# The mixer of a hybrid recurrent, pooling and Fourier block: another order of work, gate products in quarters, pooling on another engine

### What is the reference?

```python
def rglru_direction(u, wa, ba, wx, bx, lam, h0, reverse):
    uh = u.reshape(B, N, 8, 64)                                   # 8 heads of 64 channels
    r  = sigmoid(einsum('bnhi,hij->bnhj', uh, wa) + ba)           # gate a
    ig = sigmoid(einsum('bnhi,hij->bnhj', uh, wx) + bx)           # gate x
    log_a = -8.0 * r * softplus(-lam)
    a, b = exp(log_a), sqrt(-expm1(2 * log_a)) * (ig * u)
    return scan(h[t] = a[t] * h[t-1] + b[t], from h0)             # forward, or reversed

def token_mixer(h, ...):
    z = h @ w_in                        # columns: 512 x | 512 g | 256 p | 256 f
    u = conv4(z_x)                      # centred convolution of width 4 along the tokens
    hf, hb = rglru_direction(u, forward), rglru_direction(u, backward)
    y_a = (hf + hb) * gelu(z_g)
    y_p = (box_mean_2d(z_p, w = 2, 4, 8, 16) - z_p) @ pool_w * pool_scale
    y_f = fft2(z_f).real @ fourier_w
    return concat(y_a, y_p, y_f) @ w_out
```

### What does the change do?

- Tile order: x0 x1 g0 x2 g1 x3 g2 g3 f0 f1. So x2 is now computed with plain fp32 products and g1 with split ones.
- Gate products: the weights of gate a and gate x of the two heads lie in the four 64x64 quarters of a tile. A DMA on GpSimd's queue makes `usw`, a copy of `u` with its two halves of 64 partitions exchanged. Four products of 64x64 give both gates of one part of the tokens. They are issued between half units of the projection.
- Convolution i+1 stands ahead of the scans of tile i on VectorE; the gelu and its product stand after the scans.
- Pooling is on VectorE ahead of the first convolution; GpSimd has none of it.
- The projection uses three PSUM banks (after the first four units), the gates four.
- The forward scan writes into `Q`, so that the next tile's first gate can be taken earlier.

```diff
-        bdg = at("bdg", [P, 4, NI, P], F32, o); o += 8192
+        gw = at("gw", [P, 2, NI, P], F32, o + 1024); o += 8192
...
-        COLT = [("p", 0), ("p", 1), ("x", 0), ("g", 0), ("x", 1), ("g", 1), ("x", 2), ("g", 2), ("x", 3), ("g", 3),
+        COLT = [("p", 0), ("p", 1), ("x", 0), ("x", 1), ("g", 0), ("x", 2), ("g", 1), ("x", 3), ("g", 2), ("g", 3),
...
-        GUNITS = [(i, d, g, q) for i in range(NI) for d in range(2) for g in (1, 0) for q in range(3)]
+        GUNITS = [(i, d, q) for i in range(NI) for d in range(2) for q in range(3)]
+        zbank = lambda u: bank[u if u < 4 else u % 3]
...
+            for i in range(NI):
+                pool.wait_ge(s_conv, i + 1)
+                for h in range(2):
+                    pool.dma_start(usw[64 * h:64 * h + 64, :], U[i % 2][64 - 64 * h:128 - 64 * h, :])\
+                        .then_inc(s_usw, 16)
...
-            def gates(i, d):
-                if d == 0:
+            def gates(i, d, q):
+                a, w = GPARTS[q]
+                n = GUNITS.index((i, d, q))
+                if n % 6 == 0:
                     pe.wait_ge(s_conv, i + 1)
-                for g in (1, 0):
-                    for q, (a, w) in enumerate(GPARTS):
-                        n = GUNITS.index((i, d, g, q))
-                        if n >= 3:
-                            pe.wait_ge(s_gu, n - 2)
-                        pe.matmul(bank[4 + n % 3][:, 0:w], bdg[:, 2 * d + g, i, :], U[i % 2][:, a:a + w],
-                                  start=True, stop=True).then_inc(s_g, 1)
+                    pe.wait_ge(s_usw, 32 * (i + 1))
+                if n >= 2:
+                    pe.wait_ge(s_gu, 2 * n - 2)
+                b_a, b_x = bank[3 + 2 * (n % 2)], bank[4 + 2 * (n % 2)]
+                lo, hi = slice(0, 64), slice(64, P)
+                pe.matmul(b_a[lo, 0:w], gw[lo, d, i, lo], U[i % 2][lo, a:a + w], start=True, stop=True)
+                pe.matmul(b_x[hi, 0:w], gw[hi, d, i, hi], U[i % 2][hi, a:a + w], start=True, stop=True)
+                pe.matmul(b_a[hi, 0:w], gw[lo, d, i, hi], usw[lo, a:a + w], start=True, stop=True)
+                pe.matmul(b_x[lo, 0:w], gw[hi, d, i, lo], usw[hi, a:a + w], start=True, stop=True).then_inc(s_g, 1)
...
+            first, second = range(0, 4), range(4, KD)
             late_mod(0)
             late_mod(1)
             z_unit(2, "c")
             unit_and_mods(2, 0, 2)
             unit_and_mods(2, 1, 4)
+            z_unit(3, "c")
+            unit_and_mods(3, 0, 6)
             pe.wait_ge(s_cswc, 1)
-            for i in range(NI):
-                if i == 1:
-                    unit_and_mods(4, 0, 10)
-                    unit_and_mods(4, 1, 12)
-                elif i:
-                    z_unit(2 * i + 2, 0)
-                    z_unit(2 * i + 2, 1)
-                if i == 0:
-                    unit_and_mods(3, 0, 6)
-                    unit_and_mods(3, 1, 8)
-                elif i == 1:
-                    unit_and_mods(5, 0, 14)
-                    z_unit(5, 1)
-                else:
-                    z_tile(2 * i + 3)
-                gates(i, 0)
-                if i < NI - 1:
-                    z_unit(2 * i + 4, "c")
-                else:
-                    z_unit(10, 0, range(0, 4))
-                gates(i, 1)
-            z_unit(10, 0, range(4, KD))
-            z_unit(10, 1)
+            gates(0, 0, 0)
+            gates(0, 0, 1)
+            z_unit(3, 1, first)
+            late_mod(8)
+            gates(0, 0, 2)
+            gates(0, 1, 0)
+            z_unit(3, 1, second)
+            late_mod(9)
+            gates(0, 1, 1)
+            gates(0, 1, 2)
+            unit_and_mods(4, 0, 10)
+            z_unit(4, 1, first)
+            late_mod(12)
+            gates(1, 0, 0)
+            gates(1, 0, 1)
+            z_unit(4, 1, second)
+            late_mod(13)
+            gates(1, 0, 2)
+            gates(1, 1, 0)
+            z_unit(5, "c")
+            gates(1, 1, 1)
+            z_unit(5, 0, first)
+            late_mod(14)
+            gates(1, 1, 2)
+            z_unit(5, 0, second)
+            late_mod(15)
+            z_unit(5, 1)
+            z_tile(6)
+            gates(2, 0, 0)
+            gates(2, 0, 1)
+            z_unit(7, "c")
+            gates(2, 0, 2)
+            gates(2, 1, 0)
+            z_unit(7, 0, first)
+            gates(2, 1, 1)
+            z_unit(7, 0, second)
+            gates(2, 1, 2)
+            z_unit(7, 1)
+            z_tile(8)
+            gates(3, 0, 0)
+            gates(3, 0, 1)
+            z_unit(9, 0, first)
+            gates(3, 0, 2)
+            gates(3, 1, 0)
+            z_unit(9, 0, second)
+            gates(3, 1, 1)
+            z_unit(9, 1, first)
+            gates(3, 1, 2)
+            z_unit(9, 1, second)
+            z_tile(10)
...
+            for what, a in HIS[0:6]:
+                early_hi_part(what, a)
             take_x(0, ("c", 0))
             mod_row(0)
             take_x(0, (1,))
+            take_x(1, ("c", 0))
+            mod_row(1)
+            rec_gates(0, (0, 1))
+            take_x(1, (1,))
+            rec_root(0)
             take_g(0, (0,))
-            mod_row(1)
+            mod_row(2)
+            early_hi_part("z", 6)
+            rec_gates(1, (0,))
             take_g(0, (1,))
-            rec_gates(0)
             gelu_tanh(0)
-            for what, a in SPLIT[0:7]:
+            take_x(2, ("c",))
+            rec_gates(1, (1,))
+            take_x(2, (0,))
+            mod_row(3)
+            for what, a in HIS[7:11]:
                 early_hi_part(what, a)
-            take_x(1, ("c",))
-            take_x(1, (0,))
-            mod_row(2)
-            rec_root(0)
-            take_x(1, (1,))
+            take_x(2, (1,))
+            rec_root(1)
+            early_hi_part("z", 7)
             take_g(1, (0,))
-            mod_row(3)
-            for what, a in SPLIT[7:11]:
-                early_hi_part(what, a)
             take_g(1, (1,))
-            rec_gates(1)
+            rec_gates(2, (0,))
             gelu_tanh(1)
-            early_hi_part("z", 7)
-            for i in range(2, NI):
-                take_x(i, ("c",))
-                rec_root(i - 1)
-                take_x(i, (0, 1))
-                early_hi_part("z", 2 * i + 4)
-                take_g(i, (0,))
-                early_hi_part("z", 2 * i + 5)
-                take_g(i, (1,))
-                rec_gates(i)
-                gelu_tanh(i)
+            take_x(3, ("c",))
+            early_hi_part("z", 8)
+            rec_gates(2, (1,))
+            take_x(3, (0, 1))
+            rec_root(2)
+            take_g(2, (0,))
+            early_hi_part("z", 9)
+            take_g(2, (1,))
+            rec_gates(3, (0,))
+            gelu_tanh(2)
+            early_hi_part("z", 10)
+            rec_gates(3, (1,))
+            take_g(3, (0,))
+            take_g(3, (1,))
+            early_hi_part("z", 11)
             rec_root(3)
+            gelu_tanh(3)
...
+            def pooled(m):
+                z = yT[:, :, 4 + m, :]
+                add = lambda o_, a_, b_: link(tt(o_, a_, b_, ALU.add))
+                lo, hi = slice(0, 64), slice(64, P)
+                r0, r1 = ((6, 25), (0, 32))[m]
+                dve.wait_ge(s_zu, UNIT[(("p", m), 1)] + 1)
+                dve.memset(P0[:, r0:GRID_PAD, :], 0.0)
+                dve.memset(P0[:, GRID_PAD + ROWS:r1, :], 0.0)
+                link(dve.tensor_copy(P0[:, GRID_PAD:GRID_PAD + ROWS, :].rearrange("p (t r) c -> p t (r c)", r=2), z))
+                add(P1[:, r0:r1 - 1, :], P0[:, r0:r1 - 1, :], P0[:, r0 + 1:r1, :])
+                if m == 1:
+                    add(P0[:, 0:29, :], P1[:, 0:29, :], P1[:, 2:31, :])
+                    add(P1[:, 0:25, :], P0[:, 0:25, :], P0[:, 4:29, :])
+                a, b, c_ = ((7, 6, 8), (4, 0, 8))[m]
+                e0, e1 = ((6, 73), (0, 80))[m]
+                dve.memset(C0[:, :, e0:8], 0.0)
+                dve.memset(C0[:, :, 8 + COLS:e1], 0.0)
+                dve.tensor_copy(C0[lo, :, 8:8 + COLS], P1[lo, a:a + ROWS, :])
+                add(C0[hi, :, 8:8 + COLS], P1[hi, b:b + ROWS, :], P1[hi, c_:c_ + ROWS, :])
+                add(C1[:, :, e0:e1 - 1], C0[:, :, e0:e1 - 1], C0[:, :, e0 + 1:e1])
+                if m == 1:
+                    add(C0[:, :, 0:77], C1[:, :, 0:77], C1[:, :, 2:79])
+                    add(C1[:, :, 0:73], C0[:, :, 0:73], C0[:, :, 4:77])
+                dve.tensor_copy(C0[lo, :, 0:COLS], C1[lo, :, a:a + COLS])
+                add(C0[hi, :, 0:COLS], C1[hi, :, b:b + COLS], C1[hi, :, c_:c_ + COLS])
+                icr = K("icr")[:, m * ROWS:(m + 1) * ROWS].unsqueeze(2)
+                icc = K("icc")[:, m * COLS:(m + 1) * COLS].unsqueeze(1)
+                link(tt(C0[:, :, 0:COLS], C0[:, :, 0:COLS], icr.to_broadcast([P, ROWS, COLS]), ALU.mult))
+                link(tt(C0[:, :, 0:COLS], C0[:, :, 0:COLS], icc.to_broadcast([P, ROWS, COLS]), ALU.mult))
+                z4 = z.rearrange("p t (r c) -> p t r c", c=COLS)
```

(156 more changed lines are left out.)

11 lines of the change are left out of this document (5 added, 6 removed).

### What does the profiler show before the change?

How to read it: one execution, slowest core, us unless ns; L and a number is a source line. 1 busy time by engine, 2 the same in 40 slices (tenths; PEclk the granted TensorE clock), 3 DMA queues, 4 the chain that set the end, 5 groups by cost and what they waited for, 6 DMA issues and landing times.

```text
span 868.6 us, 12291 instructions
## 1 busy us (share of the span) xinstructions
PE 785.9 (90%) x3985; PEld 587.7 (68%) x3986; DVE 609.2 (70%) x701; ACT 437.9 (50%) x543; POOL 207.1 (24%) x194
## 2 busy tenths in 40 slices
PE   2799998999999999993689999999999999999970
PEld 0455343476767787883568888888888888888850
DVE  2340587989879854566798895588865889747866
ACT  3242167496695522233246665266562577435562
POOL 2007993000000000000314143331432315412120
PEclk9999999999999999997789999999999999999995
DMA  9965744200304435335675995959959599957784
GB/s 353 363 167 172 251 138 152 91 25 25 97 1 184 180 122 217 123 144 195 243 277 173 369 375 209 330 188 379 376 200 340 181 377 376 371 165 234 267 304 185
DMA packets 85244, 193.65 MB, mean 223 GB/s; under 512 B 10708, under 2 KB 23138, under 8 KB 85214
## 3 DMA queue, kind: packets, MB, share of 16 engines
q1 hardware_dynamic: 77730, 167.51, 53.2%
q0 software_dynamic: 7120, 25.15, 11.0%
q10 hardware_dynamic: 364, 0.60, 0.2%
HBM read 169.12 MB, written 24.66 MB: 223 GB/s over the span
## 4 chain that ended last, share of the span: by engine, by line
PE 77%; DVE 8%; ACT 5%; DMA 4%; issue 3%; SPq 1%; POOL 1%; ACTq 0%; POOLq 0%; DVEq 0%
PE bank L1157 9%; PE bank L1159 9%; PE bank L1158 9%; PE bank L865 9%; PE bank L1181 5%; PE bank L1180 5%; PE bank L1179 5%; PE bank L1047 3%; PE bank L1048 3%; PE bank L1049 3%; PE bank L910 3%; PE bank L1146 2%; DMA mfirst<-in_mod_w 2%; PE bank L862 2%; PE bank L860 2%
## 5 line engine op out<-in xcount | busy, mean ns | idle before, releaser
L1860 DVE TENSOR_TENSOR gu<-raw_gu,gu 128x2048 fp32r<-128x2048 f32 x64 | 145.1, 2286 | 24.3 <-ACT gu L1487 24.1
L1157 PE MATMUL bank<-gu,xp 128*128 128x512 f32 x368 | 146.4, 398 | 3.5 <-DVE xp L1954 2.4
L1487 ACT ACTIVATE gu<-raw_gu 128x2048 fp32r<-128x2048 f32 x64 | 122.2, 1918 | 49.5 <-PE bank L1159 39.4
L1159 PE MATMUL bank<-gu,xp 128*128 128x512 f32 x368 | 144.4, 392 | 0.0
L1158 PE MATMUL bank<-gu,xp 128*128 128x512 f32 x368 | 143.9, 391 | 0.0
L2022 DVE TENSOR_TENSOR dn<-raw_dn,dn 128x1024 fp32r<-128x1024 f32 x64 | 75.9, 1221 | 24.4 <-ACT dn L1523 23.6
L865 PE MATMUL bank<-hT,wring 128*128 128x512 f32 x192 | 88.6, 609 | 0.0
L1157 PEld LDWEIGHTS bank<-gu,xp 128*128 128x128 f32 x368 | 69.6, 189 | 18.3 <-issue 2.9
L1159 PEld LDWEIGHTS bank<-gu,xp 128*128 128x128 f32 x368 | 69.5, 189 | 14.9
L1158 PEld LDWEIGHTS bank<-gu,xp 128*128 128x128 f32 x368 | 69.7, 189 | 13.8
L1179 PE MATMUL bank<-dn,hp 128*128 128x512 f32 x184 | 74.2, 403 | 3.6 <-DVE hp L2044 3.6
(11 more groups left out here) (343 smaller groups left out, 1469.4 us busy)
## 6 DMA issues: line engine op xcount, KB each, us to landing
raw_gu<-in_expert_w_gate SPq DMA_DIRECT2D x64, 512.0 KB, 7.9
raw_gu<-in_expert_w_up SPq DMA_DIRECT2D x64, 512.0 KB, 9.2
raw_dn<-in_expert_w_down SPq DMA_DIRECT2D x64, 512.0 KB, 11.1
mring<-in_mod_w SPq DMA_DIRECT2D x18, 1024.0 KB, 5.9
mfirst<-in_mod_w SPq DMA_DIRECT2D x6, 1024.0 KB, 18.7
wring<-in_w_in SPq DMA_DIRECT2D x12, 512.0 KB, 3.7
xt<-in_x SPq DMA_DIRECT2D x2, 2048.0 KB, 12.2
xr<-in_x SPq DMA_DIRECT2D x8, 512.0 KB, 3.7
```

What stands on the lines that cost most here:

```text
L1157: pe.matmul(bank[g][:], x_hi, w_hi, start=k == 0, stop=False)
L1159: mm = pe.matmul(bank[g][:], x_lo, w_hi, start=False, stop=k == KD - 1)
L1487: A_(gu[j][0][:], raw_gu[j][:], ACT.Copy).then_inc(s_hgu, 1)
L1860: tt(gu[j][1][:], raw_gu[j][:], gu[j][0][:].bitcast(F32), ALU.subtract).then_inc(s_logu[j], 1)
```

### What were the times without the change?

| what | value |
|---|---|
| median time of three runs | 868.91 us (868.14 to 869.57) |
| the profiled execution, time and span | 870.38 us, 868.6 us |
| TensorE busy, from 100 to 260 us | 153.3 of 160 us |
| VectorE busy, from 60 to 100 us, then from 100 to 140 us | 5.7 and 36.2 of 40 us |
| GpSimd busy, from 60 to 140 us | 66.9 us |
| ScalarE busy, from 140 to 260 us | 88.9 of 120 us |
| granted TensorE clock, from 100 to 300 us | 0.96 to 1.00 in each 40 us |

### What happened to the run time?

New time over old: 1.0063, so slower.

The changed kernel takes 874.30 us (median of 13 runs, 870.08 to 878.66) beside 868.99 us of the kernel before (13 runs, 867.36 to 870.14) on the same chip: ratio 1.0063, interval 1.0052 to 1.0075, so it is slower, by 5.3 us. The profiled execution has 875.62 us and a span of 873.8 us.

A forecast was written before the change was run, and what follows sets the result against it. The prediction took the order of TensorE's work to bound the mixer. Quarters saving 18 us plus 7 us of waits removed, less 12 us of new waits, gave 13 us; less 1 us for plain fp32, about 857 us, between 846 and 869.

The forecast's parts named there:

- If four quarters run at once: Gate products on TensorE in the mixer: about 37 us before, half the time in quarters, saving about 18 us.
- TensorE is busy for 153 of 160 us: Mixer, 100 to 260 us: TensorE's order of work bounds it; reordering alone can remove only 6.7 us of waits.
- I expect TensorE to wait some 3 to 5 us at each of three tiles: Mixer: new chain of gates, scaling, convolution, swap and next gates makes TensorE wait 12 us in all.
- The swap: DMA exchange of u's halves between convolution and next gates in the mixer, reckoned at 5 us.
- some 7 us of waits that go: Mixer: TensorE waits expected to disappear, set against 12 us of new waits.
- Pooling on VectorE: Before the first convolution: some 27 us, frees VectorE later, shortens the first tile, mostly off TensorE's path.
- the tile in plain fp32: Tile x2 in the mixer, now computed in plain fp32: a cost of 1 us.
- What moves these two earlier: Mixer's end: moving last gated output (269.1 us) and last projection unit earlier moves all that follows by as much.
- The rival, quarters one after another: Gate products in the mixer: quarters run serially, gates take 75 us, kernel about 895 us; chance of slower 0.18.

### Why was the prediction wrong?

The forecast was 857 us, between 846 and 869; measured were 874.30 us beside 868.99 before.

**Main cause.** The exchange of u's halves that the quarter products need. With the exchange left out (the second pair of quarters reading u itself), the kernel reached its first expert 12.2 us earlier, at 407.83 instead of 419.99 us. With full 128x128 gate products put back in the same new order, which need no exchange, the whole kernel took 866.06 us: 8.2 us less than the changed kernel, and 0.3% less than the one before. So the reordering and the pooling on VectorE are worth keeping; the quarters with an exchange by DMA are what made the kernel slower. In the mixer the exchange takes back all that order, pooling and quarters win; the 5 us by which the kernel is longer appear behind the mixer, in the experts, and their cause stays open.

**"If four quarters run at once, they take half the time, a saving of about 18 us": right for TensorE, wrong for the kernel.** Four quarters start within 0.02 us of each other and the next four 0.45 us later; two full products of 512 columns, for which they stand, take 0.85 us. But the sum counted all 18 us as time of the path. With the exchange left out, quarters brought the first expert 7.8 us ahead of full products in the same order (407.83 against 415.65), not 18. TensorE then waited 5.0 us for ScalarE to take the gates out of PSUM and 4.8 us for VectorE to split weights, where with full products it waited 1.9 and 3.2 us, and it was at the 1.2 GHz level for 10.2 us instead of 3.4. This is the term that was most mis-sized: that TensorE is busy for 153 of 160 us says that it is the next limit, not that the others are 18 us behind.

**"I expect TensorE to wait some 3 to 5 us at each of three tiles, 12 us in all": near in sum, short in detail.** The waits for the exchange are 13.9 us at four tiles (4.1, 4.43, 4.35, 1.03), and leaving it out gave 12.2 us. That this is so near the forecast 12 is partly luck: with the 13.9 us of waits gone, TensorE waited 4.8 us for VectorE, which it had not before, and was at the lower clock level for 10.2 us instead of 13.7. The swap was reckoned at 5 us; the first took 5.63, the median 4.3. The clock was left out of the forecast: ahead of the output projection there are four stretches of 3.4 us at the 1.2 GHz level, where the kernel before has two (at 145.0 and 288.3 us); two more, at 1.7 us each, are 3.4 us. Only a part of it is the exchange's, as 10.2 of these 13.7 us at the lower level stay without it.

**"Against some 7 us of waits that go": too much.** Before, TensorE waits 8.2 us in the mixer, most of it for ScalarE to take gates (4.1) and for a modulation copy (2.5). In the new order with full products most of that fell away, but it waited 5.1 us elsewhere (3.2 for VectorE's split of weights, 1.9 for ScalarE's taking), and the first expert began only 4.0 us earlier.

**Pooling on VectorE "should take some 27 us" and is "mostly off TensorE's path": right.** It ran from 68.4 to 99.9 us, 31.5 us with its small waits instead of 27, while TensorE was busy without a break up to 100 us. The convolution of 256 elements behind it fell from 3.97 to 0.50 us, with GpSimd idle.

**Sum of the mixer**, by the first expert's start: order and pooling -4.0 (forecast -6: 7 us of waits less 1 us for the tile in plain fp32), quarters -7.8 (forecast -18), exchange +12.2 (forecast +12), together +0.3 us in place of the forecast -12. Each part is a difference of single traces, good to about 2 us.

**"What moves these two earlier moves all that follows by as much": failed as well.** The two points (end of the last gated product, 270.4 us before, where the forecast names its start, 269.1; load of the output weights) moved by less than 0.4 us, yet the kernel became 5.3 us longer. In its trace 4.9 us lie in the experts, whose code is the same: 453.8 us from the first expert's transposes to the end, against 448.9. There a wave of expert weights ends in a tail of some 4 us at 8 to 41 GB/s, the next starts 2 to 3 us later, and ScalarE waits 12.3 us for the down weights between 436 and 560 us instead of 1.7. A second trace of the same kernel has 10.7 us of that wait and 451.1 us for the experts, but not the tail. It is not the copies on GpSimd's queue: copies a fifth smaller, added to the kernel before with no product waiting for them, cost 1.3 us, and the experts took 449.8 us. It is not the new TensorE code as such: with the exchange moved to ScalarE's queue the products are the same, and the experts took 450.1 us. With 1.4 us of extra products ahead of them the experts of the changed kernel took 450.9 us, with 2.8 us 454.3, so it seems to hang on the instants at which transfers and products meet. In the three traces with the longest experts TensorE was at its full clock some 20 us behind the first transposes, where the seven others have 3.4 or 6.8 us at the 1.2 GHz level, and the third set began 1.6 to 2.3 us sooner after the first than in the seven others; the loss came after that, with 6.3 to 7.2 us of ScalarE's waits for down weights ahead of the ninth set (1.7 to 4.8 in the others). These are seen together, and no run sets one of them alone. So the cause stays open; the changed kernel's runs spread over 8.6 us, those of before over 2.8.

**The rival, quarters one after another (895 us), did not occur.**

### What carries over to other kernels?

Work taken off a busy engine is worth only the distance to the next limit: before counting it in full, ask which engine or transfer that engine would wait for next, and leave the new dependence out once to see its price. A smaller product that needs its operand moved across partitions first puts that move's whole latency (here 4.3 us, 5.63 the first time) into the chain of every tile, and the idle array can pay again at the lower clock. Changes that come in one bundle should be timed apart: here the order and the pooling alone made the kernel 0.3% faster, and the quarters hid it.

### What did the hardware show that was not expected?

- The exchange copies landed later when ScalarE issued them (median 6.9 us for 320 KB) than when GpSimd did (4.3 us), and the kernel took 890.77 us. They were also issued at other instants, so it is not shown that the queue alone does it.
- A wait of 2.80 us for ScalarE, ahead of the product at 245.78 us, was followed by the 1.2 GHz level from 246.4 to 249.8 us with TensorE busy: a short wait can cost more than its length. It does not each time: in the trace with 2.8 us of extra products behind the mixer, the same wait of 2.80 us, ahead of the product at 246.47 us, is followed by none; and the kernel before, whose wait of 2.52 us is followed by the lower level at 145.0 us, has none behind the same wait (2.53 us) in its trace with 1.4 us of extra products.
- A wave of expert weights that ran at 338 to 426 GB/s ended in 41, 29, 25 and 8 GB/s in four successive 1 us slices, and the next wave was asked for 2.4 us later than before (470.9 instead of 468.6 us). A second trace of the same kernel has no such tail.
- 1.4 us of extra products, put in some 80 us ahead of the experts, moved the kernel's time by less than its runs spread (873.95 against 874.30 us). In its trace, a run of 876.24 us, the first expert began 3.6 us later, 2.2 of them lost ahead of the extra products.
